# Layer B of a two-layer decoder step: value products in pairs, tokens normed before the gate and up projection, down slabs ordered by part

**Profile.** The page is one execution under the profiler, slowest core; times in us unless marked ns, Lnnn a source line. Parts: engine busy times, 40 slices in busy tenths (PEclk is TensorE's granted clock), DMA queues, the critical chain, the costliest instruction groups (busy, mean ns, idle before and its releaser), DMA issues.

```text
span 1045.6 us, 17412 instructions; the slowest of 8 cores (1037.6 to 1045.6 us)
## 1 busy us (share of the span) xinstructions
PE 998.2 (95%) x7021; PEld 949.4 (91%) x7021; DVE 643.0 (61%) x978; ACT 458.0 (44%) x776; POOL 230.2 (22%) x206
## 2 busy tenths in 40 slices
PE   5999999899999999999999999999998997999896
PEld 5897878799999999999999999999997777999796
DVE  6476676744697842577634776435246426889863
ACT  7534545443435531254422544334144425766551
POOL 0042332202210000000000000034147214555562
PEclk9999999999999999999999999999999979999998
DMA  6710010112264432122231222225955002676660
GB/s 192 218 52 21 23 40 21 41 44 79 71 147 97 139 104 79 61 81 81 89 90 45 81 90 101 74 81 155 320 161 189 26 1 82 220 224 228 215 202 27
DMA packets 33761, 112.17 MB, mean 107 GB/s; under 512 B 4450, under 2 KB 5986, under 8 KB 33394
## 3 DMA queue, kind: packets, MB, share of 16 engines
q1 hardware_dynamic: 33298, 108.13, 33.4%
q0 software_dynamic: 384, 2.93, 0.9%
HBM read 107.42 MB, written 8.03 MB: 110 GB/s over the span
## 4 chain that ended last, share of the span: by engine, by line
PE 68%; DVE 15%; ACT 7%; issue 7%; POOL 3%; DMA 1%; SPq 0%; DVEq 0%; ACTq 0%; POOLq 0%
PE PS L1712 35%; PE PS L1892 21%; PE PS L1966 3%; DVE SA L1329 3%; ACT SA L946 3%; DVE T L1667 2%; PE PS L1967 1%; ACT WH L858 1%; PE PS L2074 1%; DVE SA L1322 1%; DVE WL L588 1%; DVE T L1583 1%; ACT WMORE L858 1%; POOL QB L790 1%; PE PS L2023 1%
## 5 line engine op out<-in xcount | busy, mean ns | idle before, releaser
L588 DVE TENSOR_TENSOR WL<-RAW,WH 128x1024 fp32r<-128x1024 f32 (+1 forms) x129 | 166.8, 1296 | 80.3 <-ACT WH L858 79.9
L858 ACT CAST WH<-RAW 128x1024 fp32r<-128x1024 f32 (+1 forms) x142 | 145.6, 1027 | 150.8 <-PE PS L1712 87.2
L1712 PE MATMUL PS<-XH,WH 128*128 128x324 f32 (+1 forms) x448 | 104.2, 314 | 11.7 <-DVE XL L1248 11.7
L1712 PE MATMUL PS<-XL,WH 128*128 128x324 f32 (+1 forms) x448 | 101.9, 309 | 0.0
L1712 PE MATMUL PS<-XH,WL 128*128 128x324 f32 (+1 forms) x448 | 101.9, 309 | 0.0
L1712 PEld LDWEIGHTS PS<-XH,WH 128*128 128x128 f32 x448 | 75.2, 191 | 20.1 <-issue 18.7
L688 POOL COPY SQS<-SQ 128x648 f32<-128x648 f32 x2 | 1.5, 727 | 374.8 <-ACT SQ L878 374.8
L1412 DVE TENSOR_TENSOR X<-PS,X 128x648 f32<-128x648 f32 x32 | 26.6, 833 | 91.4 <-PE PS L1712 91.4
L1712 PE MATMUL PS<-HH,WL 128*128 128x324 f32 x352 | 80.8, 311 | 0.0
L1712 PE MATMUL PS<-HL,WH 128*128 128x324 f32 x352 | 80.8, 311 | 0.0
L1712 PE MATMUL PS<-HH,WH 128*128 128x324 f32 x352 | 80.6, 310 | 0.0
(11 more groups left out here) (265 smaller groups left out, 2398.3 us busy)
## 6 DMA issues: line engine op xcount, KB each, us to landing
RAW<-in_w_gu SPq DMA_DIRECT2D x88, 512.0 KB, 4.6
RAW<-in_w_dn SPq DMA_DIRECT2D x32, 448.0 KB, 4.2
RAW<-in_w_dn SPq DMA_DIRECT2D x16, 512.0 KB, 4.2
RAW<-in_w_qB SPq DMA_DIRECT2D x12, 512.0 KB, 9.9
RAW<-in_w_qA SPq DMA_DIRECT2D x8, 512.0 KB, 5.6
RAW<-in_w_oA SPq DMA_DIRECT2D x8, 512.0 KB, 3.5
X<-in_xq SPq DMA_DIRECT2D x8, 324.0 KB, 9.4
XLOW<-in_xlow SPq DMA_DIRECT2D x8, 256.0 KB, 8.3
```

The costliest lines, as they stand in the source:

```text
L588: engine.tensor_tensor(lo, source(item), hi.bitcast(F32), ALU.subtract).then_inc(S[sem], 1)
L858: nc.scalar.copy(split(item)[0], source(item)).then_inc(S["wh"], 1)
L1712: ins = mm(PS[:, b + c, 0:width], w[:, k * P:(k + 1) * P], x[:, k, a:a + width], start=(k == 0 and n == 0), stop=(k == nk - 1 and n == 2))
```

**Timings so far.**

| what | value |
|---|---|
| median of 3 runs | 1050.42 us (1048.68 to 1051.8) |
| profiled execution, its own time | 1047.36 us |
| its span on the slowest core (of 1037.6 to 1045.6 us) | 1045.6 us |
| TensorE matmul busy | 998.2 us, 95% |
| VectorE busy | 643.0 us, 61% |
| ScalarE busy | 458.0 us, 44% |
| GpSimd busy | 230.2 us, 22% |
| chain that ended last | TensorE 68%, VectorE 15%, ScalarE 7%, issue 7%, GpSimd 3% |

**Reference program.**

```python
def rms_norm(x, g):
    xf = x.astype(jnp.float32)
    y = xf * lax.rsqrt(jnp.mean(xf * xf, axis=-1, keepdims=True) + EPS)
    return y.astype(x.dtype) * g

def swiglu(x, w_gu, w_dn):
    gate, up = jnp.split(x @ w_gu, 2, axis=-1)
    return (jax.nn.silu(gate) * up) @ w_dn
...
            op = dilated_prompt(qp, kbp, vbp, slopes_b)
            osm = dilated_sample(qs, kcb, vcb, slopes_b)
            xp = xp + op.reshape(bp, tp, B_SLOTS * HEAD_DIM) @ w_o_b[b]
            xs = xs + osm.reshape(bs, ts, B_SLOTS * HEAD_DIM) @ w_o_b[b]
        xp = xp + swiglu(rms_norm(xp, g_ffn[l]), w_gate_up[l], w_down[l])
        xs = xs + swiglu(rms_norm(xs, g_ffn[l]), w_gate_up[l], w_down[l])
    y_prompt = rms_norm(xp, g_final)
```

**Modification.** Five things change, all in layer B. The value products of two slots that lie in different halves of the PSUM partitions are issued in turn, after the second of the two units is ready, from two buffers (`PTB`, `PTB1`). The squares for the norm ahead of gate and up are summed by TensorE with products against a tile of ones, in place of GpSimd's additions. The tokens are multiplied by gain and `RBB` into `HFB`, and that is split into `XB`, so that the norm's factor must be there before the first product of `gu1`. VectorE's multiplication of every `gu1` result by `RBB` goes. The down slabs of two output tiles are taken part by part, and no longer one output tile after the other.

```diff
--- before.py
+++ after.py
@@ -100,7 +100,7 @@
         self.first["gu1"] = len(self.slabs)
         self.slabs += [("w_gu1", r, 0, KT) for r in range(2 * FT)]
         self.first["dn1"] = len(self.slabs)
-        self.slabs += [("w_dn1", m, f0, n) for m in range(KT) for f0, n in PARTS]
+        self.slabs += [("w_dn1", 2 * i + x, f0, n) for i in range(KT // 2) for f0, n in PARTS for x in range(2)]
         self.users, self.last, self.turn = {}, [None] * 4, 0
         self.count = {"evac": 0, "aevac": 0}
@@ -155,10 +155,9 @@
         self.last = [None] * 4
         for i in range(4):
             self.use(("oB", i), "evac")
+        self.use(("sums", 3, 1), "aevac")
         for f in range(FT):
             self.use(("gu1", f), "evac")
-            if f == 0:
-                self.use(("sums", 3, 1), "aevac")
         for i in range(4):
             self.use(("d1", i), "evac")
         self.use(("sums", 4, 1), "aevac")
@@ -454,6 +453,7 @@
         VTB = at("VTB", [P, 4, QT], o_vtb)
         QB1 = at("QB1", [P, 12, T1], o_vtb)
+        PTB1 = at("PTB1", [P, 640], o_vtb + 48 * T1)
         T2 = at("T2", [P, 2, 2, BT], o_rb)
...
@@ -595,7 +595,17 @@
         UNITS.insert(SAMPLE, ("s", 0))
         SAMPLE_VALUES = (6, 7, 8, 9)
-        VALUES = [x for x in PROMPT_UNITS if x + 3 < SAMPLE_VALUES[-1]] + [SAMPLE] + [x for x in PROMPT_UNITS if x + 3 >= SAMPLE_VALUES[-1]]
+        def partner(i):
+            x = PROMPT_UNITS.index(i)
+            return PROMPT_UNITS[x ^ 1] if UNITS[i][0] == "t" else i
+        early = [x for x in PROMPT_UNITS if max(x, partner(x)) + 3 < SAMPLE_VALUES[-1]]
+        VALUES = early + [SAMPLE] + [x for x in PROMPT_UNITS if x not in early]
+        def turned(i):
+            return (PTB, PTB1)[PROMPT_UNITS.index(i) % 2]
         def scored(i):
@@ -682,7 +692,7 @@
                 pool.wait_ge(S["sq"], KT * n + k + 1)
                 if k == 0:
-                    if n:
+                    if n in (1, 2):
                         pool.wait_ge(S["sums"], n)
                     nc.gpsimd.tensor_copy(total, square).then_inc(S["sqs"], 1)
@@ -814,8 +824,6 @@
             for i in range(4):
                 pre(first["oB"] + i)
-                for m in (2 * i, 2 * i + 1):
-                    accumulate(3, m, SQSB[:], SQB[:, m % 2, :])
             for f in range(FT):
                 pre(first["gu1"] + 2 * f)
                 pre(first["gu1"] + 2 * f + 1)
@@ -868,7 +876,10 @@
             def root(n, part, out, ps):
-                act.wait_ge(S["sums"], n + 1)
+                if n == 3:
+                    act.wait_ge(S["sqs"], 4 * KT)
+                else:
+                    act.wait_ge(S["sums"], {0: 1, 1: 2, 2: 3, 4: 4}[n])
                 nc.scalar.activation(out, ps, ACT.Sqrt, bias=EPSB[:], scale=1.0 / DM).then_inc(S["aevac"], 1)
             def feed(n, k, g, key):
@@ -1120,11 +1131,11 @@
                     nc.scalar.copy(PTSB[:, 0:6, :], PS[:, 4, 0:384].rearrange("p (c n) -> p c n", n=64))
                     nc.scalar.copy(PTSB[0:NEWT, 6, :], PS[0:NEWT, 4, 384:448]).then_inc(S["b_pt"], 1)
                     return
-                if before(i, 1) is not None:
-                    act.wait_ge(S["b_pv"], VALUES.index(before(i, 1)) + 1)
+                if before(i, 2) is not None:
+                    act.wait_ge(S["b_pv"], VALUES.index(before(i, 2)) + 1)
                 n = scored(i)[2]
-                nc.scalar.copy(PTB[:, 0:n], flat(4, 2, n)).then_inc(S["b_pt"], 1)
+                nc.scalar.copy(turned(i)[:, 0:n], flat(4, 2, n)).then_inc(S["b_pt"], 1)
             def values_b():
@@ -1177,8 +1188,6 @@
                 square_free(n, k)
                 ins = nc.scalar.activation(SQB[:, k % 2, :], XR[:, k, :], ACT.Square)
                 ins.then_inc(S["sq"], 1)
-                if n == 3:
-                    high_b(k, g)
             pre(first["oB"])
             for i in range(5):
@@ -1190,24 +1199,30 @@
                     if i < 4:
                         pre(first["oB"] + i)
+            def normal_high_b():
+                root(3, 1, RBB[:], PS[:, 2 * PLAN.pair(("sums", 3, 1)), 0:BT])
+                for k in range(KT):
+                    act.wait_ge(S["xnb"], k + 1)
+                    nc.scalar.copy(XB[:, k, 0, :], HFB[:, k % 2, :]).then_inc(S["xbh"], 1)
             def hidden_b(f):
                 act.wait_ge(S["hf"], f + 1)
                 nc.scalar.copy(HB[:, f, 0, :], HFB[:, f % 2, :]).then_inc(S["hbh"], 1)
             def silu_b(f):
-                act.wait_ge(S["t2"], 6 + f + 1)
+                wait_user(act, ("gu1", f))
                 nc.scalar.activation(T2[:, f % 2, 0], T2[:, f % 2, 0], ACT.Silu).then_inc(S["silu"], 1)
+            normal_high_b()
             for f in range(FT):
                 pre(first["gu1"] + 2 * f)
                 if f:
                     silu_b(f - 1)
                 pre(first["gu1"] + 2 * f + 1)
                 second_halves(("gu1", f), first["gu1"] + 2 * f + 1)
-                if f == 0:
-                    root(3, 1, RBB[:], PS[:, 2 * PLAN.pair(("sums", 3, 1)), 0:BT])
-                else:
+                if f:
                     hidden_b(f - 1)
             silu_b(FT - 1)
             hidden_b(FT - 1)
@@ -1647,24 +1662,33 @@
             for i in range(5):
                 if i < 4:
                     add_residual_b(i, ("oB", i), 3)
-                if i:
-                    for k in (2 * i - 2, 2 * i - 1):
-                        rest_b(k, 4, KT + k)
-                    if i < 4:
-                        pre(first["oB"] + i)
+                if i and i < 4:
+                    pre(first["oB"] + i)
+            def normal_b():
+                invert(3, RBB[:], ("sums", 3, 1))
+                dve.wait_ge(S["rb"], 5)
+                for k in range(KT + 1):
+                    if k < KT:
+                        if k >= 2:
+                            dve.wait_ge(S["xbl"], KT + k - 1)
+                        nc.vector.scalar_tensor_tensor(HFB[:, k % 2, :], XR[:, k, :], gain(4, k), RBB[:], ALU.mult, ALU.mult).then_inc(S["xnb"], 1)
+                    if k:
+                        dve.wait_ge(S["xbh"], KT + k)
+                        nc.vector.tensor_tensor(XB[:, k - 1, 1, :], HFB[:, (k - 1) % 2, :], XB[:, k - 1, 0, :].bitcast(F32),
+                                                ALU.subtract).then_inc(S["xbl"], 1)
             def hidden_rest_b(f):
                 dve.wait_ge(S["hbh"], f + 1)
                 nc.vector.tensor_tensor(HB[:, f, 1, :], HFB[:, f % 2, :], HB[:, f, 0, :].bitcast(F32), ALU.subtract).then_inc(S["hbl"], 1)
             for f in range(FT):
+                if f == 0:
+                    normal_b()
                 pre(first["gu1"] + 2 * f)
                 pre(first["gu1"] + 2 * f + 1)
-                if f == 0:
-                    invert(3, RBB[:], ("sums", 3, 1))
-                    dve.wait_ge(S["rb"], 5)
-                t2 = both_halves(("gu1", f), lambda: dve.wait_ge(S["hf"], f - 1) if f >= 2 else None)
-                nc.vector.tensor_tensor(t2, t2, RBB[:].unsqueeze(1).to_broadcast([P, 2, BT]), ALU.mult).then_inc(S["t2"], 1)
+                both_halves(("gu1", f), lambda: dve.wait_ge(S["hf"], f - 1) if f >= 2 else None)
                 if f:
                     hidden_rest_b(f - 1)
             hidden_rest_b(FT - 1)
@@ -2059,20 +2083,29 @@
             def values_b(i):
                 kind, j = UNITS[i]
+                if kind == "t" and partner(i) > i:
+                    return
                 pe.wait_ge(S["b_pt"], i + 1)
                 if kind == "w":
                     pe.wait_ge(S["b_ttr"], len(UNITS) - 1)
-                blocks = (3, 4, 5, 0) if kind == "w" else (0, 1, 2, 3, 5)
-                for y in range(4 if kind == "w" else 1):
-                    slot = 4 * j + y if kind == "w" else j
-                    p, kk = slot // 2, slot % 2
-                    r = slice(64 * kk, 64 * kk + 64)
-                    o = PS[r, 3, PER * p:PER * p + PER] if kind == "w" else PS[r, 6, P * p:P * p + P]
-                    for x, blk in enumerate(blocks):
-                        rhs = PTB[:, P * x + PER * y:P * x + PER * y + PER] if kind == "w" else PTB[:, P * x:P * x + P]
-                        ins = mm(o, VB[:, blk, slot * HD:slot * HD + HD], rhs, start=(x == 0), stop=(x == len(blocks) - 1))
-                ins.then_inc(S["b_pv"], 1)
+                    blocks = (3, 4, 5, 0)
+                    for y in range(4):
+                        slot = 4 * j + y
+                        p, kk = slot // 2, slot % 2
+                        for x, blk in enumerate(blocks):
+                            ins = mm(PS[64 * kk:64 * kk + 64, 3, PER * p:PER * p + PER], VB[:, blk, slot * HD:slot * HD + HD],
+                                     turned(i)[:, P * x + PER * y:P * x + PER * y + PER], start=(x == 0), stop=(x == len(blocks) - 1))
+                    ins.then_inc(S["b_pv"], 1)
+                    return
```

(31 more changed lines are left out.)

**Forecast.** TensorE was taken to bound the kernel, by its own work through attention and gate/up and by waits for VectorE at the two seams. Terms: -7 + 5 - 6 = -8, predicting 1042.5 us, range 1037 to 1049.

**Effect.** Faster: a run takes 0.58% less time than it did.

The changed kernel takes 0.9942 of the time of before, 95% interval 0.9922 to 0.9963: some 6 us less on 1050.42 us. In its profiled execution the second die was slowed, so rows of after come from core 2, on the other die.

A forecast was written before the change was run, and what follows sets the result against it.

The forecast's parts named there:

- -7 us in attention: Layer B attention: pairing value products saves 7.0 us, the second buffer about 1 us; 7 us of the 8 kept.
- +5 us at the seam ahead of gate/up: Ahead of gate/up: norm work now comes first, an estimated 8 us of idle TensorE, partly offset; 5 us lost.
- -6 us at the seam ahead of down: Ahead of down: last hidden tiles needed about 4 us later, norm's multiplication out of their chain; 6 us gained.
- VectorE's multiplications are off the path: Claim that VectorE's multiplications, like GpSimd's sums, are off the path; no gain was counted for them there.
- The term: Layer B's 80 value products: 12.4 us at 155 ns each, paired 5.4 us at 68 ns; 7.0 us less.
- the wait for ScalarE's copy: End of attention: TensorE waited 0.93 us; the second buffer frees the copy from earlier value products, worth about 1 us.
- the first of its two reasons: Seam ahead of down: taken by parts, the last hidden tiles are needed about 4 us later.

**Why the forecast total came near while two of its steps failed.**

The forecast was 8 us less, from -7 us in attention, +5 us at the seam ahead of gate/up and -6 us at the seam ahead of down. Measured were about 6 us less (ratio 0.9942, interval 0.9922 to 0.9963). By stages (medians of the cores) it was -1.1, +5.7 and -7.7 us, and -2.3 us in gate/up, which the forecast had put at nothing. So the total came near by luck: attention gave 5.9 us less than forecast, and gate/up and down 4.0 us more.

**The main cause of the gain is that VectorE no longer multiplies every gate/up result by the norm's factor.** With that one operation left out of the kernel before, and nothing else changed, the time fell to 0.9913 of before: gate/up from 90.9 to 88.9 us, down from 54.6 to 47.0 us. In the changed kernel the two stages gain 9.9 us, and the factor, now applied to the tokens first, costs 4.3 to 5.7 us at the seam. The step "VectorE's multiplications are off the path" was wrong. It was read from TensorE hardly waiting during gate/up (1.5 us on core 2, for weight slabs). What that hid is how late VectorE was. ScalarE's copy and VectorE's work for the last gate/up pair, core 2 before (down began at 973.0 us):

```profile
978.71 0.43 ACT L1107 COPY TMP<-PS 128x336 f32<-128x336 f32 x1
...
979.17 0.51 DVE L1583 TENSOR_TENSOR T<-PS,TMP 128x336 f32<-128x336 f32 x1 [0.20 <-ACT TMP L1107]
979.33 2.07 POOL L588 TENSOR_TENSOR WMORE<-RAW,WMORE 128x896 fp32r<-128x896 f32 x1
...
979.71 2.06 DVE L1667 TENSOR_TENSOR T<-T,RBB 128x336 f32<-128x336 f32 x1
...
982.07 0.42 PE L1966 MATMUL PS<-HB,WH 128*128 128x336 f32 x1 [2.93 <-DVE HB L1658]
```

and after (down began at 975.8 us):

```profile
976.03 0.44 ACT L1118 COPY TMP<-PS 128x336 f32<-128x336 f32 x1 [1.04 <-PE PS L1990]
...
976.50 0.51 DVE L1598 TENSOR_TENSOR T<-PS,TMP 128x336 f32<-128x336 f32 x1 [1.35 <-ACT TMP L1118]
...
977.05 0.34 ACT L1216 ACTIVATE T<-T 128x168 f32<-128x168 f32 x1 [0.34 <-DVE T L1598]
```

In the kernel before, the last pair's copy began 5.7 us after TensorE had gone on to down, in the changed one 0.2 us. The last hidden tile was ready 10.5 us behind the start of down before, and 3.1 us behind it in the changed kernel. Before, the copy's lag had grown on the way: none at the first pair, 2.8 us at the seventh, 5.0 us at the 13th, and 4.8 to 6.1 us from there on. It came due at the one place where TensorE needs the last hidden tiles. Behind that wait 6.8 us ran at 1.2 GHz, which by an estimate costs half of them, and TensorE waited 0.5 us more for a weight slab, and so 3.9 us of waiting became 7.7 us. VectorE was hardly ever free: of the 80 us from 890 to 970 us, on core 2, it worked 71.0 us before and waited for ScalarE for another 8.4 us; in the changed kernel it was 63.1 and 15.3 us.

How much of it is the length of the multiplication, and how much its meeting with GpSimd? The records of before show such a meeting: the multiplication took 2.06 us in place of 0.51 and ended 0.37 us after GpSimd's split (981.77 against 981.40 us), while the addition, with one input in PSUM, took 0.50 us in the mean. The Trainium skill, SBUF — State Buffer, section "Who interferes with whom", says that an instruction of VectorE with two SBUF inputs contends with one of GpSimd that reads SBUF, and that whichever is first keeps the other out in full; the trace agrees with it. But the multiplication's own meeting is not what decided: with the addition of the two halves done a second time in its place, which was never held up (0.49 to 0.51 us each), the last pair was still taken up 5.4 us late, the down stage took 52.6 us, and the ratio was 0.9965. The subtraction that follows then took 785 ns in place of 325: the delay by GpSimd passed on to the next operation with two SBUF inputs. The addition, the operation in the multiplication's place and the subtraction together took 1.92 us per pair before, 1.79 us with the second addition, and 1.29 us with the multiplication left out. So half a microsecond more per pair in VectorE's sequence was enough. Whether the multiplication would be harmless with GpSimd out of VectorE's way altogether is not shown, since no kernel here was free of that meeting.

**Attention, forecast -7 us, was the step that failed by most.** Medians of the cores went from 71.3 to 70.2 us, and with the value products put back alone the kernel took 0.9919 of before, not slower than with them paired. Two kernels that differ in the pairing alone (both with the new order of the down slabs and the norm of before) took 0.9945 with it and 0.9944 without. Three reasons:
- The term was over-sized. The 80 products that took 12.4 us included some at half clock; on a core without that they took 10.4 us, and paired 6.2 us. That is 4.2 us, not 7, and it is about what that core gained: 71.3 to 66.9 us of attention.
- The last pair gained nothing. From one turning of probabilities to the next it is 2.97 us before and after; the wait for ScalarE's copy grew from 0.96 to 2.20 us. The copy stands behind the exponential of the last unit in ScalarE's order, and that waits for scores and VectorE. The forecast had put this wait down to the value products and a single buffer. A run with the copy ahead of the exponential was not made.
- What was left went to a lowered clock. Stretches at 1.2 GHz long enough to make attention over 74 us or the output projection over 10 us (13.7 us or more at one piece) came on 13 of 24 profiled cores with pairing and on 5 of 40 without. Core 2 of the changed kernel, spared of them, took 66.9 us for attention; core 0 took 75.5 us, and the slowest core sets the time. That the stretches come more often with pairing is shown by these counts; what in the thinner work brings them stays open. On core 0 the clock fell at 846 us, after 16 us in which TensorE had been busy throughout and had waited for nothing.

**The seam ahead of gate/up (from the first product of the output projection to the end of the first gate/up pair), forecast +5 us, was right** in its mechanism and nearly in its size: +5.7 us in the median, +4.3 us on the cores that spent no more of it at 1.2 GHz than before. TensorE stood still for 6.7 us (8 were forecast) behind the last squares, the table load, the root and the reciprocal, and the first pair then took 6.0 to 7.5 us, against 9.2 us before with its wait.

**The seam ahead of down, forecast -6 us, came to -7.7 us, but not for the first of its two reasons.** The forecast named the new order, by which the last hidden tiles are needed about 4 us later, and then the multiplication, gone from the chain of those tiles. With the slabs again taken by output tile in the changed kernel, down still took 47.0 us: the order is worth nothing there. The multiplication alone is worth all of it, and not as one step ahead of the last tiles, but by the lag of all pairs. Alone, in the kernel before, the order saves 5.0 us of that stage (54.6 to 49.6). The order and the missing multiplication mend the same wait, so their gains do not add. The same holds for the early norm beside the new order: with the norm of before, the ratio was 0.9945, the same within the intervals. And gate/up gave 2.3 us that the forecast had not counted.

**What to carry to other kernels.**

An engine for which hardly anyone waits in a long stage may still fall behind in it: compare when it takes up the last item of the stage with when TensorE leaves it, for that lag is paid at the next seam. Here an operation of half a microsecond per item was enough to build 5.4 us of it. Two parts of a change that mend the same wait are worth the larger of them, not the sum. A row of durations that holds stretches at half clock is no measure of what a better order of the same work saves; and on eight cores a gain that a lowered clock takes back on some of them is no gain in the time.

**What the runs showed of the hardware.**

Pairing products of 64 columns over both halves of the PSUM partitions brought them from 130 to 78 ns each (80 in 10.4 and 6.2 us, core 2); at full clock 20 paired ones took the 1.31 us that 10 had taken. The TensorE clock fell to 1.2 GHz with no wait of TensorE between 830 and 846 us ahead of it. The stretches of core 0 of the changed kernel (TensorE's busy time is the first figure behind the length, the granted clock the third from the end):

```profile
830.00:838.00 8.00, 8.00 (x71) 6.88 (x69) 2.78 (x5) 2.64 (x6) 2.36 (x4) 1.00 0.00 0
838.00:846.00 8.00, 8.00 (x74) 6.76 (x75) 2.54 (x8) 2.85 (x5) 1.61 (x3) 1.00 0.01 2
846.00:854.00 8.00, 8.00 (x54) 5.66 (x50) 0.00 (x0) 0.69 (x1) 0.29 (x1) 0.50 0.00 0
```

Taking away an operation of VectorE that GpSimd holds up did not free the time for which it was held: with the multiplication (1098 ns in the mean, 0.51 us at its shortest) gone from the kernel before, the subtraction behind it took 792 ns in the mean in place of 325.
